# Expert stage of a hybrid decoder block: results added on chip through one-hot products, rows gathered per pair of blocks

## What was changed

`xs_d`, its zeroing by 25 stores, the scatter, the stores of results and the read at the end go. `h2_tok` is stored once to `h2_d` in token order, with one row of zeros behind it. A table slot -> token is made by products of one-hot tiles (`oh_lo`, `oh_val`); each pair's 128 rows come by one indirect DMA from `h2_d`. A second product of the same kind gives each slot its weight. The results of a pair are kept in `y_pair` (128 slots x 1024). VectorE makes `combine`, a one-hot of token against slot times weight (128 x 512), and TensorE adds a pair's results to all tokens by 8 products of 128x128 with 128x512, placed one after each of the 8 steps of the first products of the next pair's second block; VectorE adds each of the 8 results to `x1_tok`. The router works on `x1_tok` turned, with `norm2_g` multiplied into its weights and the inverse RMS applied to the logits, and selects experts tile by tile. SyncE's weight loads keep their order and their waits.

```diff
-            nc.gpsimd.indirect_dma_start(out=xs_d, out_offset=..., in_=h2_tok[:, t, :], in_offset=None)   # 8 of them
+            for t in range(TILES):
+                pool.wait_ge(h2_ready, 2 * t + 2)
+                pool.dma_start(h2_d[t * P:(t + 1) * P, :], h2_tok[:, t, :]).then_inc(h2_stored, 16)
...
-                    pool.dma_start(xs_d[bass.ds(w * BLOCK, BLOCK), :], y_out[u]).then_inc(YST[u], 16)
+            def fetch_rows():
+                nc.gpsimd.indirect_dma_start(
+                    out=xs_sb, out_offset=None, in_=h2_d,
+                    in_offset=bass.IndirectOffsetOnAxis(ap=cur_i, axis=0)).then_inc(rows_got, 16)
...
# VectorE
+            def add_rows(i, n):
+                x = x1_tok[:, n // 2, n % 2 * 512:(n % 2 + 1) * 512]
+                dve.wait_ge(comb_mm, i * 8 + n + 1)
+                return V.tensor_tensor(x, x, bk[COMB[n % 2]], ALU.add)
+            def combine_rows(i):
+                dve.wait_ge(picked, i + 1)
+                V.tensor_scalar(combine, tok_row, cur_f[:, 0:1], cur_f[:, 1:2], ALU.is_equal, ALU.mult).then_inc(comb_ready, 1)
+            def expert_pair(i, before, final):
+                if before is not None:
+                    for n in range(2 * TILES):
+                        add_rows(before, n).then_inc(acc_ready, 1)
+                    dve.wait_ge(acc_ready, before * 8 + 8)
+                combine_rows(i)
+                gated(i * 2 + 1, 1)
+                copy_y(i * 2, 0)
+                if not final:
+                    gated(i * 2 + 2, 0)
+                copy_y(i * 2 + 1, 1)
...
# TensorE
+            def combine_tile(i, n):
+                if n == 0:
+                    pe.wait_ge(ycopy_a, i * 2 + 2)
+                    pe.wait_ge(ycopy_b, i * 2 + 2)
+                    pe.wait_ge(comb_ready, i + 1)
+                if n >= 2:
+                    pe.wait_ge(acc_ready, i * 8 + n - 1)
+                t, h = n // 2, n % 2
+                mm(bk[COMB[n % 2]], combine[:, t * P:(t + 1) * P], y_pair[:, h * 512:(h + 1) * 512], True, True).then_inc(comb_mm, 1)
+            def first_products(w, u, seen, pair, combined):
+                for k in range(KT):
+                    rows = xgT[:, k, u * BLOCK:(u + 1) * BLOCK]
+                    mm(bk[u][0:BLOCK, :], rows, w1_sb[u][:, k, :], k == 0, k == KT - 1)
+                    last = mm(bk[u][BLOCK:P, :], rows, w3_sb[u][:, k, :], k == 0, k == KT - 1)
+                    if combined is not None:
+                        combine_tile(combined, k)
...
                     if more:
-                        first_products(w + 1, 1 - u, next_seen)
+                        first_products(w + 1, 1 - u, (i + 1 + u) * 16, i + u, None if u else before)
...
+            pe.wait_ge(sel_ready, TILES + 1)
+            for n in range(2 * TILES):
+                last = mm(bk[7][:, 0:MAX_PAIRS], oh_lo[:, n, :], oh_val[:, n, :], n == 0, n == 2 * TILES - 1)
+            last.then_inc(pos_mm, 1)
...
# ScalarE, per block: the SiLU of the next block now comes ahead of the copy of this block's result
+                    if u == 0 or not final:
+                        silu(w + 1, 1 - u)
                     act.wait_ge(y2_mm, w + 1)
```

More of the change, by code:

```diff
@@ L212, in hybrid_block_kernel @@
         sq_row = k6(D_MODEL)
+        tok_row = k6(SEQ)
         k8 = taker(ring_t)
@@ L216, in hybrid_block_kernel @@
         e_l = lg[:, :, 4:36]
-        rt = [k8(TILES * 32).rearrange("p (t n) -> p t n", t=TILES) for _ in range(7)]
+        rt = [k8(TILES * 32).rearrange("p (t n) -> p t n", t=TILES) for _ in range(5)]
+        ohs = rt[1:3]
+        sel2 = k8(2 * TILES * 32).rearrange("p (k m) -> p k m", k=2)
         gs = [k8(TILES * 4).rearrange("p (t n) -> p t n", t=TILES) for _ in range(3)]
-        sm = [k8(TILES) for _ in range(12)]
+        sm = [k8(TILES) for _ in range(10)]
+        weights = k8(2 * TILES)
+        sm += [weights[:, 0:TILES], weights[:, TILES:2 * TILES]]
         thr = k8(32 * 8).rearrange("p (n b) -> p n b", n=32)
@@ L224, in hybrid_block_kernel @@
         ones32 = k8(32)
-        r_f = [k8(TILES), k8(TILES)]
+        r_f = k8(2 * TILES)
+        tok_id = k8(2 * TILES)
+        oh_lo = k8(2 * TILES * PAIR_ROWS).rearrange("p (n s) -> p n s", n=2 * TILES)
+        oh_hi, oh_val = (k8(2 * TILES * MAX_PAIRS).rearrange("p (n w) -> p n w", n=2 * TILES) for _ in range(2))
+        slots = k8(2 * MAX_PAIRS).rearrange("p (w c) -> p w c", c=2)
+        cur_f = k8(2)
+        hid = k8(EXPERT_FF)[0:BLOCK]
+        hidT = k8(FT * BLOCK).rearrange("p (k s) -> p k s", k=FT)
+        sq_sum = k8(2 * TILES)
+        eps_c = k8(1)
         item_w = k8(MAX_EXTRA)
@@ L349, in _ @@
             row(rows[1][96:120], a["conv_b"][0], 24)
+            row(rows[1][120:128], a["norm2_g"][0], 8)
             row(rows[2][0:16], a["mnorm_g"][0], 16)
@@ L371, in load_pair @@
                     sp.dma_start(ring[s], w_cols(w_in, 0, c * P + s * D_MODEL)).then_inc(w_loaded[s], 16)
[L374 to L380, removed]
+            sp.wait_ge(zero_ready, 1)
+            sp.dma_start(h2_d[SEQ:SEQ + 1, :], zero_row).then_inc(zero_stored, 16)
+            with sp.Fori(1, PAIRS) as c:
                 load_pair(c)
@@ L538, in _ @@
                 group(g)
[L541 to L548, removed]
@@ L555, in _ @@
-            pool.dma_start(xs_sb[0], xs_d[0:BLOCK, :]).then_inc(XB_IN[0], 16)
-            pool.dma_start(xs_sb[1], xs_d[BLOCK:2 * BLOCK, :]).then_inc(XB_IN[1], 16)
+            before_last = pool.value_load(item_i[0:1, MAX_BLOCKS + 1:MAX_BLOCKS + 2], min_val=N_EXPERTS // 2 - 2, max_val=MAX_BLOCKS // 2 - 2)
+            pool.wait_ge(toks_ready, 2)
             pool.wait_ge(xg_tr, 1)
[L560 to L569, removed]
-                    pool.dma_start(xs_d[bass.ds(w * BLOCK, BLOCK), :], y_out[u]).then_inc(YST[u], 16)
@@ L572, in _ @@
[L572 to L586, removed]
@@ L587, in _, with pick_slots @@
-            for n in range(4):
-                pool.wait_ge(YG[n], 16 * TILES // 2)
+            pick_rows(1)
+            pool.wait_ge(idx_ready, 3)
+            fetch_rows()
+            pool.wait_ge(toks_ready, 3)
+            def pick_slots(i):
+                nc.gpsimd.tensor_copy(cur_f.unsqueeze(1), slots[:, bass.ds(i, 1), :]).then_inc(picked, 1)
+            pick_slots(0)
+            with pool.Fori(0, before_last) as i:
+                pool.wait_ge(xg_tr, i + 2)
+                pick_rows(i + 2)
+                pool.wait_ge(idx_ready, i + 4)
+                pool.wait_ge(comb_ready, i + 1)
+                pick_slots(i + 1)
+                fetch_rows()
@@ L591, in _ @@
+            pool.wait_ge(comb_ready, last_pair)
+            pick_slots(last_pair)
         @block.scalar
@@ L790, in _, with copy_x1T @@
                 gates(jj, False)
-            def copy_h2T(t):
-                for h in range(2):
[L795 to L808, removed]
+            def copy_x1T(n):
+                t, h = n // 2, n % 2
+                act.wait_ge(norm_tr, 2 * TILES + n + 1)
+                nc.scalar.activation(x1T[:, 4 * h:4 * h + 4, t * P:(t + 1) * P],
+                                     bk[6 + h].rearrange("p (k t) -> p k t", k=4), ACT.Copy).then_inc(x1T_ready, 1)
+            for t in range(TILES):
+                for h in range(2):
+                    n = 2 * t + h
+                    act.wait_ge(x1_done, n + 1)
+                    if n > 0:
+                        act.wait_ge(sumsq_ready, TILES + n)
+                    nc.scalar.activation(sq_row[:, 0:512], x1_tok[:, t, h * 512:(h + 1) * 512], ACT.Square,
+                                         accum_out=sq_sum[:, n:n + 1]).then_inc(sumsq_ready, 1)
+                    if h == 1:
+                        act.wait_ge(ms_ready, t + 2)
+                        nc.scalar.activation(sm[1][:, t:t + 1], sm[0][:, t:t + 1], ACT.Sqrt, scale=1.0 / D_MODEL, bias=eps_c).then_inc(rms_ready, 1)
+                    if n > 0:
+                        copy_x1T(n - 1)
+            copy_x1T(2 * TILES - 1)
             act.wait_ge(r_exp_in, 1)
@@ L825, in expert_pair, with copy_rows, silu @@
-            def expert_pair(i, first, final):
+            def copy_rows(i):
+                act.wait_ge(xg_tr, i + 1)
+                for h in range(2):
+                    nc.scalar.activation(xgT[:, 4 * h:4 * h + 4, :], bk[4 + h].rearrange("p (k s) -> p k s", k=4),
+                                         ACT.Copy).then_inc(xg_ready, 1)
+            def silu(w, u):
+                act.wait_ge(h13_mm, w + 1)
+                nc.scalar.activation(silu_hi, bk[u][0:BLOCK, :], ACT.Silu).then_inc(silu_ready, 1)
@@ L1376, in _, with scaled_rows @@
-            lk(V.tensor_tensor(over, rt[0][:, TILES - 1, :].unsqueeze(2).broadcast_to([P, 32, 8]), thr, ALU.is_gt))
+            def scaled_rows(t, f):
+                q = slice(f * D_MODEL // KT // 2, (f + 1) * D_MODEL // KT // 2)
+                V.scalar_tensor_tensor(h2_tok[:, t, :].rearrange("p (k q) -> p q k", k=KT)[:, q, :],
```

(212 more changed lines are left out.)

250 lines of the change are left out of this document (92 added, 158 removed).

## What the kernel has to compute

```python
x = x + merged @ w_out
h2 = rmsnorm(x, norm2_g)
g_p, g_idx = top_k(softmax(h2 @ w_rg + b_rg), 1)
e_sel = (h2 @ w_re + b_re).reshape(t, 4, 8)[group g_idx]
e_p, e_idx = top_k(softmax(e_sel), 2)
weights = g_p * e_p / sum(e_p);  eid = g_idx * 8 + e_idx
for each expert e, xblk = its rows of h2:
    yblk = (silu(xblk @ w_e1[e]) * (xblk @ w_e3[e])) @ w_e2[e]
x = x + segment_sum(yblk * weights, token)
out = rmsnorm(x, final_g)
```

## Where the time went without the edit

| what | value |
|---|---|
| median of 3 runs | 1902.31 us (1895.83 to 1904.64) |
| profiled execution, its own time | 1895.72 us |
| its span | 1894.0 us |
| TensorE matmul busy | 1642.1 us, 87% |
| VectorE busy | 751.7 us, 40% |
| ScalarE busy | 397.1 us, 21% |
| GpSimd busy | 138.7 us, 7% |
| mean granted TensorE clock | 0.937 |
| HBM read, written | 289.30 MB, 27.85 MB |

### One profiled run, no edit

The page is one execution under the profiler, slowest core; times in us unless marked ns, Lnnn a source line. Parts: engine busy times, 40 slices in busy tenths (PEclk is TensorE's granted clock), DMA queues, the critical chain, the costliest instruction groups (busy, mean ns, idle before and its releaser), DMA issues.

```text
span 1894.0 us, 18949 instructions
## 1 busy us (share of the span) xinstructions
PE 1642.1 (87%) x6896; PEld 860.7 (45%) x6896; DVE 751.7 (40%) x1317; ACT 397.1 (21%) x587; POOL 138.7 (7%) x151
## 2 busy tenths in 40 slices
PE   6999999999998999999699999992887788778772
PEld 3477657765773444444344444451332333333330
DVE  4777787777753656474500000123011101110013
ACT  3323322332214233334100000010111101111111
POOL 0000000000000101010100000002000000000002
PEclk9999999999999999999799999995888988898886
DMA  4310221011103222222022224614999999999994
GB/s 129 111 67 23 89 89 66 22 33 33 34 23 103 92 73 91 75 89 67 22 78 78 78 78 132 226 66 173 355 392 401 394 398 397 403 395 398 394 396 146
DMA packets 144189, 317.61 MB, mean 168 GB/s; under 512 B 8986, under 2 KB 117756, under 8 KB 131356
## 3 DMA queue, kind: packets, MB, share of 16 engines
q1 hardware_dynamic: 136524, 291.41, 42.5%
q0 software_dynamic: 7584, 25.70, 3.9%
q10 hardware_dynamic: 48, 0.07, 0.0%
HBM read 289.30 MB, written 27.85 MB: 167 GB/s over the span
## 4 chain that ended last, share of the span: by engine, by line
PE 69%; DMA 17%; DVE 7%; issue 2%; ACT 2%; SPq 1%; POOL 1%; DVEq 0%; POOLq 0%; ACTq 0%
PE bank L1465 67%; DMA arena<-in_w_e 16%; PE bank L1568 1%; DVE ymT L1080 1%; DVE arena L1020 1%; PE bank L1531 1%; DVE arena L1284 1%; DVE arena L1195 0%; DVE arena L1218 0%; DVE ygT L1442 0%; DVE arena L1263 0%; SPq L456 0%; DVE arena L1220 0%; PE bank L1712 0%; DMA arena<-in_x 0%
## 5 line engine op out<-in xcount | busy, mean ns | idle before, releaser
L1465 PE MATMUL bank<-arena,ymT 128*64 128x512 f32 (+2 forms) x2816 | 556.5, 492 | 63.8 <-DMA arena<-in_w_e 54.1
L1465 PE MATMUL bank<-hT,ring 128*128 128x512 f32 x1312 | 590.0, 599 | 9.4 <-DVE arena L1195 7.5
L1465 PEld LDWEIGHTS bank<-arena,ymT 128*64 128x64 f32 (+1 forms) x2816 | 292.5, 171 | 313.0 <-issue 291.7
L1465 PEld LDWEIGHTS bank<-hT,ring 128*128 128x128 f32 x1312 | 243.0, 191 | 293.4 <-issue 289.5
L1465 PE MATMUL bank<-arena 128*64 128x128 f32 (+4 forms) x1144 | 200.4, 381 | 32.0 <-DVE arena L1229 12.3
L1426 DVE COPY ymT<-bank 64x512 f32<-64x512 f32 x32 | 22.2, 693 | 462.2 <-PE bank L1465 462.2
L1465 PEld LDWEIGHTS bank<-arena 128*64 128x64 f32 (+2 forms) x1144 | 123.1, 176 | 118.1 <-issue 54.5
L1465 PE MATMUL bank<-ymT,ring 128*128 128x512 f32 x256 | 111.2, 592 | 0.0
L838 ACT ACTIVATE ymT<-bank 64x512 f32<-64x512 f32 x32 | 19.0, 593 | 425.3 <-PE bank L1465 425.3
L1306 DVE TENSOR_TENSOR arena<-arena,bank 128x512 f32<-128x512 f32 x8 | 5.5, 686 | 252.9 <-PE bank L1465 252.9
L1465 PE MATMUL bank<-const,ymT 64*128 64x64 f32 x128 | 28.8, 307 | 77.6 <-DVE ymT L1420 51.8
(11 more groups left out here) (297 smaller groups left out, 1351.0 us busy)
## 6 DMA issues: line engine op xcount, KB each, us to landing
arena<-in_w_e SPq DMA_DIRECT2D x96, 2048.0 KB, 15.5
ring<-in_w_in SPq DMA_DIRECT2D x82, 512.0 KB, 3.9
xs_d<-ygT SPq DMA_DIRECT2D x25, 512.0 KB, 6.3
ymT<-xs_d POOLq DMA_DIRECT2D x34, 256.0 KB, 11.6
arena<-acs_d SPq DMA_DIRECT2D x4, 2048.0 KB, 7.4
ring<-in_w_mamba_o SPq DMA_DIRECT2D x16, 512.0 KB, 3.7
xs_d<-ymT POOLq DMA_DIRECT2D x32, 256.0 KB, 8.1
ring<-in_w_rwkv_o SPq DMA_DIRECT2D x8, 512.0 KB, 3.8
```

The lines of the kernel that those rows point to most:

```text
L1465: return T.matmul(dst, lhsT, rhs, start=start, stop=stop, skip_group_check=True)
```

## On the chip

Change in run time: +3.8%.

The change made the kernel slower: 1969.46 us (median of 4 runs, 1967.38 to 1981.52) against 1900.29 us, a ratio of 1.0376, estimated from the single runs, with a 95% interval of 1.0344 to 1.0409. The profiled execution has a span of 1968.4 us, 74.4 us more than before.

The account below looks back on a forecast made before the run. The prediction took the expert loop to be bound by a chain of products, weight issue and landing, 34.3 us a turn, with DMA queues running dry after the change; 1902 + 35 - 32 = 1905 us, range 1862 to 1942.

Parts of the forecast that it names:

- A turn becomes 12.2 + 6.9 + 1.7 + 15.8 = 36.6 us: Expert loop: products, adding products, way to issue, landing; 2.3 us more a turn than before, 35 us over 15 turns.
- their price in a run of their own kind: Expert loop: 8 added full products at the same kernel's output product cost, 0.86 us each, 6.9 us a pair.
- all that was queued ahead: DMA queue in the expert loop: about 4.4 of the 20.2 us landing are transfers still queued ahead.
- The latency on an empty queue: Weight landing in the expert loop: could take as much as a higher clock gives back, 1 to 2 us a turn.
- a higher clock: TensorE in the expert loop: a clock nearer 1.0 than 0.86 could give back 1 to 2 us a turn.
- Off the loop the sum: Before and after the expert loop: savings of 18 us and 14 us, together the 32 us subtracted.
- From the last logits to the first products: Routing before the loop: 36 us, mostly the scatter and the read behind it; one gather makes it 18 us less.
- At the end 14 us less: Last second product to end, 33 us: 8 products and adds replace store, gather and adds, saving 14 us.
- The way to the other side: Expert loop: TensorE holds full clock, turn 34.7 us, savings at both ends stay, 1876 us; chance of faster 0.40.

## Looking back

### Why the prediction was wrong

The forecast was 1905 us, within 1862 to 1942, with faster and slower about even. 1969.5 us is outside, on the slow side. The main cause of the slowdown is where the 8 adding products stand: between the landing of one set of weights and the issue of the next, once in every turn of the expert loop (one pair of blocks). A turn grew from 34.3 to 41.1 us. The forecast named this cause; what failed is the length that it gave a turn, and in it the sizes of two parts.

**The mechanism held.** The prediction said that the time of a turn is one stretch of products, then the issue of the next weights, then their landing; that the 8 adding products were put inside that stretch, ahead of the issue; and that the DMA queue would run dry. The trace after shows just this chain, and in each turn 5 us with 0 GB/s. That it is the main cause is shown by moving the same 8 products ahead of the first products, into time in which TensorE waited for weights: the kernel then takes 1849.5 us, 120 us less than the change as made and 2.8% less than the kernel before. Leaving the products and their adds out of all pairs but the last gives 1853.7 us, no better. Their 120 us are the place, not the work. Why the moved products even beat the kernel before in the loop (513.7 us against 543.5) fits the bytes: a turn moved 13.6 MB before and moves 13.1 MB without the store of results, which at the measured 397 and 401 GB/s is 34.3 and 32.7 us; the turns measured 34.3 and 32.5.

**The turn was mis-sized.** "A turn becomes 12.2 + 6.9 + 1.7 + 15.8 = 36.6 us" (the products as before, the 8 adding products, the way to the issue, the landing of three matrices) measured 21.9 + 1.6 + 17.5 = 41.1 us with 0.1 us between. Over 15 turns the growth should have cost 35 us; the loop, with its two ends, grew by 100.3 us. The 4.5 us a turn that were missed are two terms:

- The stretch took 21.9 us, not 12.2 + 6.9 = 19.1. The forecast added products at their price in a run of their own kind (0.86 us). Here each stands between products that use 64 columns of the array: such a step takes 2.06 us at the full clock, not 0.86 + 0.86. With the 8 adding products in one run behind the first products instead, still ahead of the issue, both groups together take 14.5 us at the full clock against 16.5, so alternation is 2.0 us of the 2.8; in the run the products still took 0.95 us each and not 0.86, which is the rest. The Trainium skill's page "TensorEngine Tiling (Array Packing)", section "Key Properties", says that changing the tiling mode drains TensorE. A cost of alternating is what the traces show too, 2.0 us for the 8 steps; that it is a drain, no run shows. With the products in one run the kernel was only 15 us faster (1954.4 us) and its turn 1.5 us shorter, not 2.0, as the low clock behind the wait for weights then cost up to 2.6 us and not 1.7.
- The landing took 17.5 us, not 15.8. The forecast subtracted all that was queued ahead and then let three matrices land at 398 GB/s, with the pair's gather left out of the sum. With only the first two gathers made, and one execution, it is 15.9 us, so 1.6 us of it is theirs. The latency on an empty queue, 1 to 2 us in the forecast, added nothing that shows: 15.9 us from the last issue is within 0.1 us of the bytes at 398 GB/s, and whatever the first load waits passes on the way to the last issue.

**The clock did not give anything back.** The prediction set against that latency 1 to 2 us a turn from a higher clock. The mean granted clock of the loop did rise, from 0.89 to 0.92, but behind a wait of 6.25 us the first step took 3.74 us instead of 2.06, at 1.2 GHz, the lower level (a window of 5 us there shows a mean of 0.53): the loss of 1.7 us sits in the stretch that the turn waits for. Before the change it did too: 12.2 us for the products that take 10.5 at the full clock. Only with the wait nearly gone does it vanish: with the adding products moved ahead of the first products, TensorE mostly stands some 0.5 us before the stretch, the clock is 0.99 and the stretch 10.5 us in 12 of 15 turns (12.2 in the others, one of them behind a wait of 2.0 us). The kernel without adding products stands 8.1 us there; its clock is 0.86, its stretch 12.5 us and its turn 33.4 us, against 32.5. The shorter stretch is the likely reason for these 0.9 us; no run tests it by itself, and the totals of the two, 1849.5 and 1853.7 us, lie too close to tell apart. The Trainium skill's page "TensorE: Matmul & The Clock Gate", section "Part 1: The HAM clock gate", says that the throttled clock is the default and that activity releases it. The traces agree in direction: a mean granted clock of 0.86, 0.92 and 0.99 with waits of 8.1, 6.25 and 0.5 us ahead of the stretch in the turns read.

**Off the loop the sum came near, with one of its two terms a third too large.** From the last logits to the first products 18 us less was forecast and 12.4 us measured (36.4 to 24.0): the slot table is made by 6.5 us of VectorE work, 3.6 us of products and a gather of 4.7 us one after the other. At the end 14 us less was forecast and 15.3 us measured. Together 26 to 28 us came, of 32, since the second saving made up a little for the first. The 12.4 us are steady: four variants with the same code there took 23.9 to 24.2 us from the last logits to the first products.

**The way to the other side was named too narrowly.** For the faster case, 1876 us, the forecast took a turn of 34.7 us from the full clock alone, in the order as made. In that order TensorE waited 6.25 us once a turn and began again at the lower clock; and at the full clock throughout, the stretch would still be some 20.2 us (21.9 - 1.7), and a turn an estimated 39.4 us. The saving was there, but behind another placement.

### What to carry to other kernels

Before adding work to an engine that is not full, find the stretch of its program between a landing and the issue that the next landing needs, and keep the work out of it: 7 us of products placed there cost 120 us over 15 turns, with what came along, and the same work in the wait cost nothing. A full queue of loads hides a late issue only for as long as what is queued lasts, here an estimated 4.4 us (a landing of 20.2 us less 15.8 us for its own bytes at 398 GB/s); subtract it first, then count each microsecond once a turn. Price a product in the company that it will have, not in a run of its own kind.

### What the runs showed of the hardware

- Alternating products that use two halves of 64 columns with products that use all 128, a pair of the first and one of the second per step, takes 2.06 us a step at the full clock, where separate runs take 0.86 and 0.95 us.
- After 6.2 us without work the first products ran at the lower clock: 8 steps of first products took 9.5 us instead of 6.9, and in the alternating order the first step took 3.74 us instead of 2.06.
- More work did not make the loop slower where it filled a wait: with TensorE 96% busy and the clock at 0.99 a turn took 32.5 us, where the kernel without the 8 adding products took 33.4 us at a clock of 0.86.
- The DMA engines moved 0.5 MB of gathered rows beside 6.3 MB of weights at the cost of their bytes and little more: 1.6 us of landing, where 1.3 us is their share at 398 GB/s.
